# Token blocks of 347, 347 and 346 in place of 512, 512 and 16

**Profile.** One profiled execution on the slowest core, in us unless ns is written; L12 is line 12 of the kernel. 1 busy time (PEld: TensorE's weight loads), 2 busy tenths in 40 slices (PEclk: granted clock), 3 DMA queues, 4 the chain that ended last, 5 costly groups with the idle time before them and its releaser, 6 DMA issues.

```text
span 2389.1 us, 37018 instructions; the slowest of 8 cores (2375.3 to 2389.1 us)
## 1 busy us (share of the span) xinstructions
PE 2220.7 (93%) x13098; PEld 1107.3 (46%) x13098; DVE 899.8 (38%) x1719; ACT 530.2 (22%) x1142; POOL 549.5 (23%) x771
## 2 busy tenths in 40 slices
PE   4889999999999999779889999999999999999994
PEld 1444454444445445334468844444444444444441
DVE  1340043454344444336442283232323232323267
ACT  0001203333345545415342110101010101010111
POOL 2121023454433333222024360000000000000024
PEclk9999999999999999989999999999999999999998
DMA  9457425575566575881443443434343434343402
GB/s 166 73 90 124 71 54 122 148 167 144 143 165 155 125 158 145 161 206 41 91 102 64 84 84 89 79 63 72 69 73 61 81 55 79 61 80 62 71 36 108
DMA packets 121444, 240.17 MB, mean 101 GB/s; under 512 B 11794, under 2 KB 96274, under 8 KB 107154
## 3 DMA queue, kind: packets, MB, share of 16 engines
q0 software_dynamic: 43888, 144.40, 36.5%
q1 hardware_dynamic: 77378, 93.42, 12.9%
HBM read 337.92 MB, written 44.24 MB: 160 GB/s over the span
## 4 chain that ended last, share of the span: by engine, by line
PE 83%; DMA 6%; DVE 5%; issue 3%; POOL 1%; ACT 1%; DVEq 0%; SPq 0%; another core or an unknown queue 0%; ACTq 0%; POOLq 0%
PE d L647 20%; PE d L657 19%; PE d L454 9%; PE d L422 9%; PE d L460 8%; PE d L612 5%; PE d L581 4%; PE sb L483 1%; PE xb L492 1%; DMA arena<-c_id 1%; DMA arena<-st_ret 1%; DMA C_s<-arena 1%; DMA arena<-w_out 1%; DVE arena L920 1%; DVE arena L992 1%
## 5 line engine op out<-in xcount | busy, mean ns | idle before, releaser
L657 PE MATMUL d<-arena 128*128 128x512 bf16 (+1 forms) x2304 | 511.6, 382 | 17.7 <-DVE arena L920 12.0
L647 PE MATMUL d<-arena 128*128 128x512 bf16 (+1 forms) x3072 | 469.3, 309 | 0.0
L657 PEld LDWEIGHTS d<-arena 128*128 128x128 bf16 (+1 forms) x2304 | 219.8, 97 | 308.1 <-issue 54.4
L647 PEld LDWEIGHTS d<-arena 128*128 128x128 bf16 x3072 | 225.4, 97 | 243.2 <-issue 3.2
L454 PE MATMUL d<-arena 128*128 128x512 bf16 (+1 forms) x1152 | 278.1, 389 | 0.0
L422 PE MATMUL d<-arena 128*128 128x512 bf16 x1024 | 240.7, 388 | 39.0 <-DMA arena<-c_id 35.6
L1013 DVE TENSOR_TENSOR arena<-arena,d 128x512 f32<-128x512 f32 (+1 forms) x252 | 172.9, 686 | 266.6 <-PE d L657 266.6
L1228 ACT ACTIVATE arena<-d 128x512 f32<-128x512 f32 (+1 forms) x192 | 82.3, 458 | 835.8 <-PE d L647 795.0
L1000 DVE TENSOR_TENSOR arena<-arena 128x512 bf16<-128x512 f32 (+1 forms) x192 | 132.7, 715 | 346.1 <-ACT arena L1228 345.5
L460 PE MATMUL d<-arena 128*128 128x512 bf16 x1024 | 242.1, 382 | 1.6 <-ACT arena L1100 1.6
L422 PEld LDWEIGHTS d<-arena 128*128 128x128 bf16 x1024 | 101.9, 100 | 149.9 <-issue 48.6
(11 more groups left out here) (198 smaller groups left out, 1913.0 us busy)
## 6 DMA issues: line engine op xcount, KB each, us to landing
arena<-w_in POOLq DMA_DIRECT2D x48, 1024.0 KB, 11.5
arena<-w_ff POOLq DMA_DIRECT2D x64, 512.0 KB, 5.1
arena<-w_ff POOLq DMA_DIRECT2D x32, 1024.0 KB, 8.2
arena<-st_ret SPq DMA_DIRECT2D x64, 256.0 KB, 4.2
retS_s<-arena SPq DMA_DIRECT2D x64, 256.0 KB, 3.1
arena<-st_C SPq DMA_DIRECT2D x64, 256.0 KB, 4.2
C_s<-arena SPq DMA_DIRECT2D x64, 256.0 KB, 3.2
arena<-w_out POOLq DMA_DIRECT2D x16, 512.0 KB, 12.1
```

What stands on the lines that cost most here:

```text
L647: ins = e.matmul(DB[g % 3][:, 0:n], W1[ft % 4][:, dt, :], X1T[:, dt, t0:t0 + n], start=(dt == 0), stop=(dt == 15))
L657: ins = e.matmul(DB[g % 3][0:np_, :], HT[:, fl, tt * 128:tt * 128 + np_], W2[cb][:, fl, :], start=(fl == 0), stop=(fl == 7))
```

**Starting point.**

| | us |
|---|---|
| median of 3 runs | 2401.98 |
| lowest, highest | 2397.88, 2537.8 |
| the profiled execution | 2390.61 |
| its span | 2389.1 |
| TensorE busy | 2220.7 (93%) |
| VectorE busy | 899.8 (38%) |
| GpSimd busy | 549.5 (23%) |
| ScalarE busy | 530.2 (22%) |

**Reference program.**

```python
proj = jnp.einsum('btd,de->bte', x, w_in).astype(F32)
rq, rk, rv, rg, mq, mk, mv, mo, mi, mf = jnp.split(proj, SPLITS, axis=-1)
rq = rotary(rq.reshape(B, T, RET_HEADS, RET_HEAD_DIM), pos)
...
mix = jnp.einsum('bte,ed->btd', jnp.concatenate([ret_o, m_o], axis=-1).astype(x.dtype), w_out)
x1 = layer_norm(DEEPNORM_ALPHA * x + mix, ln1_g, ln1_b)
ff = jnp.einsum('btf,fd->btd', jnp.square(jax.nn.relu(jnp.einsum('btd,df->btf', x1, w_ff1))), w_ff2)
```

**Modification.** The three token blocks of the queries, the keys and the first feed-forward are 347, 347 and 346 wide. Each of the nine steps of a query or key product takes a third of the 32 matmuls of one block (11, 11 and 10) instead of 8 wide ones or, in the ninth step, 32 narrow ones. Both halves of the features of the last block have a bank of their own. The evictions follow the blocks. The diff is cut to its core:

```diff
 def own_half(i):
-    if i < 18:
-        kind = "q" if i < 9 else "k"
-        r = i % 9
-        return (kind, r // 4, r // 2 % 2, r % 2) if r < 8 else (kind, 2, 0, 1)
-    return "v", V_ORDER[(i - 18) // 2], 0, i % 2
+    return ("q" if i < 9 else "k", i // 3 % 3, 0, i % 3) if i < 18 else ("v", V_ORDER[(i - 18) // 2], 0, i % 2)
+TB3 = ((0, 347), (347, 347), (694, 346))
+THIRD = ((0, 11), (11, 22), (22, 32))
...
-                if b < 2:
-                    for dt in range(half * 8, half * 8 + 8):
-                        ins = e.matmul(bank[:, :], WR[:, s, dt, ct * 128:(ct + 1) * 128], XT[:, dt, b * 512:(b + 1) * 512], start=(dt == 0), stop=(dt == 15))
-                else:
-                    for z in range(2):
-                        for dt in range(16):
-                            ins = e.matmul(bank[:, z * 16:z * 16 + 16], WR[:, s, dt, z * 128:(z + 1) * 128], XT[:, dt, 1024:1040], start=(dt == 0), stop=(dt == 15))
+            t0, w = TB3[b]
+            for m in range(*THIRD[half]):
+                ct, dt = divmod(m, 16)
+                g = OWN_G[hh, kind, b, ct]
+                pe.wait_ge(*free_of(g))
+                ins = e.matmul(DB[g % 3][:, 0:w], WR[:, s, dt, ct * 128:(ct + 1) * 128], XT[:, dt, t0:t0 + w], start=(dt == 0), stop=(dt == 15))
+                if dt == 15:
+                    ins.then_inc(d_full, 1)
...
-                for tb, t0, n in ((2, 1024, 16), (0, 0, 512), (1, 512, 512)):
+                for tb, (t0, n) in enumerate(TB3):
                     g = FF1_G[fs, fl, tb]
...
+                if ct == 0:
+                    v.wait_ge(qk_pool, 2 * n)
+                    e.tensor_tensor(ROT[0][:, 0:w], ps[:, 0:w], cos, ALU.mult).then_inc(rot_full, 1)
+                    e.tensor_tensor(ROT[2][:, 0:w], ps[:, 0:w], sin, ALU.mult).then_inc(freed(g)[0], 1)
                 else:
+                    e.tensor_tensor(ROT[1][:, 0:w], ps[:, 0:w], sin, ALU.mult).then_inc(rot_full, 1)
+                    e.tensor_tensor(ROT[3][:, 0:w], ps[:, 0:w], cos, ALU.mult).then_inc(freed(g)[0], 1)
...
+            e.tensor_tensor(dst[:, 0, t0:t0 + w], ROT[0][:, 0:w], ROT[1][:, 0:w], ALU.subtract).then_inc(qk_pool, 1)
+            e.tensor_tensor(dst[:, 1, t0:t0 + w], ROT[2][:, 0:w], ROT[3][:, 0:w], ALU.add).then_inc(qk_pool, 1)
```

More of the change, by code:

```diff
@@ L120, in _tables @@
             if half:
-                OWN_G[hh, kind, b, ct] = g; g += 1
+                OWN_G[hh, kind, b, half - 1 if kind in "qk" else 0] = g; g += 1
     for step in LATE:
@@ L132, in _tables @@
         for fl in range(8):
-            for tb in (2, 0, 1):
+            for tb in range(3):
                 FF1_G[fs, fl, tb] = g; g += 1
@@ L441, in dense @@
                     ins.then_inc(d_full, 1)
[L442 to L445, removed]
             if hh == 0:
-                for z in range({0: 2, 1: 4}.get(b, 5)):
+                for z in range({0: 2, 1: 3}.get(b, 5)):
                     pe.wait_ge(xo_in[z], 16)
             if kind == "v":
+                g = OWN_G[hh, "v", b, 0]
+                np_ = np_of(b)
                 pe.wait_ge(wr_in[2], 16 * (5 + hh))
                 pe.wait_ge(wr_in[3], 16 * (5 + hh))
-                np_ = np_of(b)
+                pe.wait_ge(*free_of(g))
                 for dt in range(half * 8, half * 8 + 8):
-                    ins = e.matmul(bank[0:np_, :], XT[:, dt, b * 128:b * 128 + np_], WR[:, 2:4, dt, :], start=(dt == 0), stop=(dt == 15))
-            else:
-                s = 0 if kind == "q" else 1
-                pe.wait_ge(wr_in[s], 16 * (5 + hh))
-                if b < 2:
-                    for dt in range(half * 8, half * 8 + 8):
-                        ins = e.matmul(bank[:, :], WR[:, s, dt, ct * 128:(ct + 1) * 128], XT[:, dt, b * 512:(b + 1) * 512], start=(dt == 0), stop=(dt == 15))
-                else:
-                    for z in range(2):
-                        for dt in range(16):
-                            ins = e.matmul(bank[:, z * 16:z * 16 + 16], WR[:, s, dt, z * 128:(z + 1) * 128], XT[:, dt, 1024:1040], start=(dt == 0), stop=(dt == 15))
-            if half == 1:
-                ins.then_inc(d_full, 1)
+                    ins = e.matmul(DB[g % 3][0:np_, :], XT[:, dt, b * 128:b * 128 + np_], WR[:, 2:4, dt, :], start=(dt == 0), stop=(dt == 15))
+                if half == 1:
+                    ins.then_inc(d_full, 1)
+                return
+            s = 0 if kind == "q" else 1
+            t0, w = TB3[b]
+            pe.wait_ge(wr_in[s], 16 * (5 + hh))
+            for m in range(*THIRD[half]):
+                ct, dt = divmod(m, 16)
+                g = OWN_G[hh, kind, b, ct]
+                pe.wait_ge(*free_of(g))
+                ins = e.matmul(DB[g % 3][:, 0:w], WR[:, s, dt, ct * 128:(ct + 1) * 128], XT[:, dt, t0:t0 + w], start=(dt == 0), stop=(dt == 15))
+                if dt == 15:
+                    ins.then_inc(d_full, 1)
         def qk_ready(a, kind, tb):
@@ L471, in qk_ready @@
             else:
-                for ct in range(2 if tb < 2 else 1):
+                for ct in range(2):
                     pe.wait_ge(*freed(OWN_G[a, kind, tb, ct]))
@@ L554, in attend @@
                 if not ret:
-                    pe.wait_ge(qts_dve, 4 * (a - 4) + (2 if c < 4 else 4))
+                    pe.wait_ge(qts_dve, 6 * (a - 4) + 6)
                 w = 256 if ret else 257
@@ L773, in dense @@
         def dense(hh, i):
-            kind, b, ct, half = own_half(i)
-            if half == 0:
+            kind, b, _, half = own_half(i)
+            if half == 0 or kind == "v":
                 return
+            ct = half - 1
             g = OWN_G[hh, kind, b, ct]
             ps = DB[g % 3]
-            p = hh % 2
-            if hh < 4 and kind in "qk":
+            t0, w = TB3[b]
+            if hh < 4:
                 n = (hh * 2 + (kind == "k")) * 3 + b
+                cos, sin = CS[:, 0, t0:t0 + w], CS[:, 1, t0:t0 + w]
@@ new lines, in dense @@
+                if ct == 0:
+                    v.wait_ge(qk_pool, 2 * n)
+                    e.tensor_tensor(ROT[0][:, 0:w], ps[:, 0:w], cos, ALU.mult).then_inc(rot_full, 1)
+                    e.tensor_tensor(ROT[2][:, 0:w], ps[:, 0:w], sin, ALU.mult).then_inc(freed(g)[0], 1)
+                else:
+                    e.tensor_tensor(ROT[1][:, 0:w], ps[:, 0:w], sin, ALU.mult).then_inc(rot_full, 1)
+                    e.tensor_tensor(ROT[3][:, 0:w], ps[:, 0:w], cos, ALU.mult).then_inc(freed(g)[0], 1)
+            elif kind == "q":
+                w = min(w, 1024 - t0)
+                for z in range(2):
+                    v.wait_ge(*freed(OWN_G[hh, "iw", z, 0]))
@@ L802, in dense @@
                 v.wait_ge(d_full, g + 1)
-                e.tensor_tensor(QTS[p][:, ct, b * 512:(b + 1) * 512], ps[:, :], IWROW[:, b * 512:(b + 1) * 512], ALU.mult).then_inc(qts_dve, 1)
+                e.tensor_tensor(QTS[hh % 2][:, ct, t0:t0 + w], ps[:, 0:w], IWROW[:, t0:t0 + w], ALU.mult).then_inc(qts_dve, 1)
         def sample_prep(a):
@@ L809, in sample_prep @@
             else:
-                v.wait_ge(*freed(OWN_G[a, "q", 2, 0]))
+                v.wait_ge(*freed(OWN_G[a, "q", 2, 1]))
             v.wait_ge(x_full, 16 * a)
@@ L1080, in dense @@
                 else:
-                    a_.wait_ge(qts_dve, 4 * (hh - 4))
+                    a_.wait_ge(qts_dve, 6 * (hh - 4))
                 for z in range(2):
@@ L1087, in dense @@
                 return
+            if kind in "qk":
+                ct = half - 1
             g = OWN_G[hh, kind, b, ct]
@@ L1102, in dense @@
                 a_.wait_ge(d_full, g + 1)
[L1103 to L1110, removed]
+                t0, w = TB3[b]
+                if kind == "q":
+                    a_.wait_ge(qts_dve, 6 * (hh - 4) + 2 * b + ct + 1)
+                    e.copy(QT[p][:, ct, t0:t0 + w], ps[:, 0:w]).then_inc(freed(g)[0], 1)
+                else:
+                    e.mul(KT[p][:, ct, t0:t0 + w], ps[:, 0:w], 0.0625).then_inc(freed(g)[0], 1)
         def put_mix(a, c):
@@ L1289, in dense @@
             if hh < 7 and i == 12:
-                gp.wait_ge(d_full, OWN_G[hh, "q", 2, 0] + 1)
+                gp.wait_ge(d_full, OWN_G[hh, "q", 2, 1] + 1)
                 load_w(hh + 1, 0, 0)
             if hh < 7 and i == 21:
-                gp.wait_ge(d_full, OWN_G[hh, "k", 2, 0] + 1)
+                gp.wait_ge(d_full, OWN_G[hh, "k", 2, 1] + 1)
                 load_w(hh + 1, 1, 1)
@@ L1299, in dense @@
             if hh == 7 and i >= 20 and i % 2 == 0:
-                gp.wait_ge(d_full, OWN_G[7, "k", 2, 0] + 1)
-                gp.wait_ge(qts_dve, 16)
+                gp.wait_ge(d_full, OWN_G[7, "k", 2, 1] + 1)
+                gp.wait_ge(qts_dve, 24)
                 load_wo(*divmod((i - 20) // 2, 4))
-            kind, b, ct, half = own_half(i)
-            if half == 0 or hh >= 4 or kind == "v" or (b < 2 and ct == 0):
+            kind, b, _, half = own_half(i)
+            if half < 2 or hh >= 4 or kind == "v":
                 return
```

(9 more changed lines are left out.)

**Outcome.** New time over old: 0.9856, so faster.

| | before | after |
|---|---|---|
| median, us | 2401.6 | 2358.3 |
| lowest, us | 2396.91 | 2354.81 |
| spans of the cores in the profiled execution, us | 2375.3 to 2389.1 | 2336.4 to 2356.7 |
| granted TensorE clock, mean of a core | 0.973 to 0.977 | 0.974 to 0.978 |

The ratio of the times is 0.9856, 95% interval 0.9815 to 0.9896: 1.4% less, or some 35 us of 2400, between 25 and 44.

What follows compares the result with a forecast made beforehand. The prediction took TensorE to bound the kernel where the change acts. Savings of 19, 10 and 2 us summed to 31 us, from 2402 to 2371 us; it expected 2372 us, between 2356 and 2393.

Steps and rivals of the forecast that it cites:

- forecast sum of 31 us: Whole kernel: savings of 19, 10 and 2 us, taking it from 2402 to 2371 us, 1.3% less.
- matmul terms: TensorE's savings from dropping 16-column matmuls: 19 us in the feed-forward, 10 us in queries and keys.
- First feed-forward: First product's 64 sets: 48 matmuls of 146 ns make 7.01 us instead of 7.31, saving 0.30 us each, 19 us.
- Queries and keys: Attention's 16 query and key products, each with twice as many matmuls, save 0.60 us each, 10 us.
- Shorter tail of the squaring: Second feed-forward product waited 4.8 us for squaring; a last block of 347 columns instead of 512 saves 2 us.
- waits of the attention stage: Attention: TensorE nearly always busy, waits short; part of the saving may come back as waits there, no size given.
- The way to the other side: Four rotated heads: 24 full blocks through one buffer set to GpSimd hold TensorE 3 us each, 72 us, ending at 2443 us.

**Why the prediction was right, and where its sum was off.**

The forecast was 2372 us, 1.3% less, and the measured time is 2358.3 us, inside its range and within 2%. The main cause is the one it named: the 16-column matmuls cost 26 ns from start to start, where 16 columns more in a wide block cost some 7. With the feed-forward alone changed, that stage took 977.1 us where it took 996.5; with blocks of 64, 512 and 464, uneven too but with none under 64 columns, it took 976.9 us. A second cause, of which the forecast said nothing on this side, is a wait of VectorE on GpSimd in the retention heads: with small buffers of its own for the 16-token block and nothing else changed, the kernel got 9.4 us faster (ratio 0.9961, 0.9949 to 0.9974).

That the forecast sum of 31 us came near the measured 35 is in part luck: its matmul terms gave 22 us for 29, and the wait that it left out made up for them.

Step by step:

- **First feed-forward, forecast 19 us.** It gave 14.8 us (8 slices of 58.50 to 56.65). The step that was mis-sized is the price of a 347-column matmul, taken as 347/512 of a wide one, 146 ns. One set of 48 takes 7.08 us, so it is 147.5 ns in the mean. At the granted clock of 1.00, 2.4 GHz, which the stretch from 1500 to 1600 us shows, 347 columns are 144.6 ns and 512, which took 215.8, are 213.3: each matmul has 2 to 3 ns on top, and that doesn't shrink with the block. The Trainium skill (TensorE: Matmul & The Clock Gate, section "Wait — 56ns, not 53.3ns?") gives about 2.5 ns a matmul and a minimum of about 25 ns from start to start; the trace agrees with both, by 215.8, 147.5 and 25.5 ns.
- **Queries and keys, forecast 10 us.** The mLSTM heads, which have no rotation, show 0.9 us a head, so eight heads make 7 us. The same mis-sizing.
- **Shorter tail of the squaring, forecast 2 us.** The second product gained about 4.5 us. Of these 2.0 are the forecast's: in seven of the eight slices its eighth matmul had waited 0.29 us for the slice's last square, and with the narrower last block it doesn't. But the forecast read them from the wrong row: the 4.8 us are one wait in the first slice, while a GpSimd add of 128x2048 runs (4.5 us) and the square of 346 columns takes 5.38 us instead of 0.52; after the change it is 4.7 us. The other 2.5 us were in no term, and 2.3 of them are TensorE's clock. Behind that wait the granted clock is 0.50 (1.2 GHz), and matmuls start 0.43 us apart: twelve before, nine after, 0.7 us. The last 16 matmuls of the feed-forward took 5.25 us at a granted clock of 0.68 before and 3.61 us at 1.00 after, 1.6 us, since the slower stretch came earlier there, ahead of a wait for the layer norm. Why it moved is not shown, so for the forecast this part is luck.
- **Left out of the sum: the retention heads.** The forecast called the waits of the attention stage short and gave them no term. The query and key stage made the kernel 20 us faster when it was changed alone (ratio 0.9918, 0.9895 to 0.9940), where its matmuls give 7; by the steps the retention heads gained 17 us, 13.7 more than their matmuls. VectorE had waited 14.5 us in seven narrow steps for GpSimd to clear the rotation's buffers, because the 16-token step came 0.8 us behind a wide block whose combining took GpSimd 2 x 1.27 us; and the attention's mask waited behind that. Equal blocks put three full steps between two uses. Small buffers for the 16 tokens alone took 9.4 us (6 to 12) off the kernel and some 6 off these steps. So 3 us by the kernels' times, or 8 by the steps, is the rest. So far as waits in the traces show it, it lies in 2.7 us where GpSimd is late with the attention's gate product (0.8 to 1.0 us in each of three narrow steps with the small buffers) and in 2.3 us of head 0, by which a wait of the gates' chain got shorter (5.2 to 2.9 us). This part was read from traces, not isolated.
- **The way to the other side** was that the rotation, with three full blocks, would hold TensorE 3 us a block and end at 2443 us. It named the right place with the wrong sign: the stub was what had made the rotation a hold. The forecast looked at how many blocks pass through the buffers, not at how far apart they come.

By terms, as the steps show them: 14.8 + 4.5 + 7 + 13.7 make 40 us, beside 35 us measured, between 25 and 44.

**What to carry to other kernels.**

When a remainder of a few columns runs as matmuls of its own, price it from start to start in the timeline, not by its columns; spreading the columns is worth that price less what they cost in the wider blocks. Here a narrow block of 64 columns gave the feed-forward all that even blocks gave; widths between 16 and 64 were not run. Then look at what the short step does to the other engines: a step that takes TensorE 0.8 us still pays full turns of buffers and helpers behind it, and what stands behind that wait in an engine's order may be work for another product. A wait that one row sums up is only a forecast's term when it is known where it lies: 4.8 us in one place is not 0.6 us in eight.

**What was not expected of the hardware.**

A matmul of 64 columns costs 29 ns from start to start and one of 16 columns 25.5 ns, each with a weight load of its own: the 48 columns between them cost 4 ns, where they cost 20 in a wide matmul. And a VectorE square of 128x346 that ran beside GpSimd's add of 128x2048 took 5.38 us where it takes 0.52 us alone, ending just after GpSimd's first add of 4.5 us; the square of 128x512 in the same place before took 5.41 us, so its own size made no difference there.
